# A 32-token tiling for small experts, chosen by nested branches, in a mixture-of-experts layer

### What does this kernel compute?

```python
def swiglu(h, w1, w3, w2):
    return (jax.nn.silu(h @ w1) * (h @ w3)) @ w2

def moe_swiglu(h, router, w1, w3, w2):
    logits = (h @ router).astype(jnp.float32)
    top_val, top_idx = lax.top_k(logits, TOP_K)              # TOP_K = 2
    top_w = jax.nn.softmax(top_val, axis=-1)
    combine = jnp.sum(jax.nn.one_hot(top_idx, N_EXPERTS, dtype=jnp.float32) * top_w[..., None],
                      axis=-2).astype(h.dtype)
    y = jnp.zeros_like(h)
    for e in range(N_EXPERTS):                               # N_EXPERTS = 8
        y = y + combine[..., e:e + 1] * swiglu(h, w1[e], w3[e], w2[e])
    return y
# w1[e], w3[e]: (1024, 3584); w2[e]: (3584, 1024)
```

### What was edited?

A fifth tiling, a lone tile of width 32 (`H` without a full tile), is put ahead of the others, so an expert with at most 32 tokens takes it. The hand-made loop `experts`, in which the counts were asked for one after the other and each body ended in its own jump back to the start of the loop, is replaced by the language's counted loop with nested `If`/`Else` that halve the list of tilings at each step. TensorE's wait for the expert's tokens now stands ahead of the branches, and VectorE's sums into the accumulator stand once, behind them.

```diff
-TILINGS = [(G, False, "G"), (P, True, None), (P + H, True, "H"), (2 * P, True, "F")]
+TILINGS = [(H, False, "H"), (G, False, "G"), (P, True, None), (P + H, True, "H"), (2 * P, True, "F")]
...
-        def experts(eng, name, body):
-
-
-
-            only = bass.OrderedEngineSet([eng.engine])
-            at = nc.alloc_registers(f"{name}_expert", engines=only)
-            nc.regs_mov(at, 0)
-            nc.br(f"{name}_experts", engines=only)
-            with nc.body(f"{name}_experts", valid_engines=only):
-                e = nc.snap(at, min_val=0, max_val=NE - 1)
-                count = eng.value_load(cnt[0:1, bass.ds(e, 1)], min_val=0, max_val=LAT)
-                for i, tiling in enumerate(TILINGS):
-                    asks = nc.cur_bb
-                    if i < len(TILINGS) - 1:
-                        eng.br_lt(count, tiling[0] + 1, on_true=f"{name}_tiling_{i}", on_false=f"{name}_over_{i}")
-                        nc.switch_bb(f"{name}_tiling_{i}", parent=asks)
-                    body(e, Tiling(*tiling))
-                    nc.regs_alu(at, at, 1, op=ALU.add)
-                    ends = nc.cur_bb
-                    last = f"{name}_last_{i}" if i < len(TILINGS) - 1 else f"{name}_end"
-                    eng.br_lt(at, NE, on_true=f"{name}_experts", on_false=last)
-                    if i < len(TILINGS) - 1:
-                        nc.switch_bb(last, parent=ends)
-                        eng.br(f"{name}_end")
-                        nc.switch_bb(f"{name}_over_{i}", parent=asks)
-            nc.switch_bb(f"{name}_end")
+        def by_count(eng, count, body, lo=0, hi=len(TILINGS) - 1):
+
+            if lo == hi:
+                body(Tiling(*TILINGS[lo]))
+                return
+            mid = (lo + hi) // 2
+            with eng.If(count < TILINGS[mid][0] + 1):
+                by_count(eng, count, body, lo, mid)
+            with eng.Else():
+                by_count(eng, count, body, mid + 1, hi)
...
-                pe.wait_ge(sem("hTe_ready"), e + 1)
                 if not v.p:
                     pe.sem_inc(sem("turned_p"), 4)
...
-            experts(pe, "pe", expert)
+            with pe.Fori(0, NE) as e:
+                count = pe.value_load(cnt[0:1, bass.ds(e, 1)], min_val=0, max_val=LAT)
+                pe.wait_ge(sem("hTe_ready"), e + 1)
+                by_count(pe, count, lambda v: expert(e, v))
...
-            experts(act, "act", expert)
+            with act.Fori(0, NE) as e:
+                count = act.value_load(cnt[0:1, bass.ds(e, 1)], min_val=0, max_val=LAT)
+                by_count(act, count, lambda v: expert(e, v))
...
+            with dve.Fori(0, NE) as e:
+                count = dve.value_load(cnt[0:1, bass.ds(e, 1)], min_val=0, max_val=LAT)
+                by_count(dve, count, lambda v: expert(e, v))
                 for t in range(2):
                     dve.wait_ge(sem("sc_psum"), e * 2 + t + 1)
                     for half in range(2):
                         part = acc[:, t, half * 512:half * 512 + 512]
                         dve.tensor_tensor(part, part, ps[:, (4, 6)[t] + half, :], ALU.add).then_inc(sem("acc_added"), 1)
                 dve.wait_ge(sem("acc_added"), e * 4 + 5)
...
-            experts(dve, "dve", expert)
```

More of the change, by code:

```diff
@@ L1748, in expert @@
                            .then_inc(sem("fin_v"), 1)
+            dve.wait_ge(sem("ex_ready"), 1)
+            then(dve.tensor_tensor(ex[:, :, :], ex[:, :, :], sel[:, :, 0:NE], ALU.mult))
+            then(dve.tensor_reduce(den[:, :], ex[:, :, :], AX.X, ALU.add))
+            then(dve.reciprocal(dinv[:, :], den[:, :]))
+            then(dve.tensor_tensor(wgt[:, :, 0:NE], ex[:, :, :], bc(dinv[:, :].unsqueeze(2), [P, 2, NE]), ALU.mult))
+            dve.wait_ge(sem("hAll_a"), KD // 2)
+            with dve.Fori(0, NE) as e:
+                count = dve.value_load(cnt[0:1, bass.ds(e, 1)], min_val=0, max_val=LAT)
+                by_count(dve, count, lambda v: expert(e, v))
                 for t in range(2):
```

### Where does the old version spend its time?

The page is one execution under the profiler, slowest core; times in us unless marked ns, Lnnn a source line. Parts: engine busy times, 40 slices in busy tenths (PEclk is TensorE's granted clock), DMA queues, the critical chain, the costliest instruction groups (busy, mean ns, idle before and its releaser), DMA issues.

```text
span 2285.8 us, 25525 instructions
## 1 busy us (share of the span) xinstructions
PE 2018.9 (88%) x10115; PEld 1293.7 (57%) x10116; DVE 728.1 (32%) x1156; ACT 563.1 (25%) x930; POOL 17.8 (1%) x24
## 2 busy tenths in 40 slices
PE   6999999996999999799998778777777877999896
PEld 4767666685777778676798412222222222665685
DVE  1037642223222223427533200000000002654685
ACT  2115331104222222314332200000000001553573
POOL 0000000000000000000000000000000000000000
PEclk8999999998999999899998899999999999999898
DMA  7740003131544532230053599999999999776693
GB/s 303 273 143 19 1 1 110 56 110 68 186 171 148 203 136 97 76 99 31 1 166 129 204 409 405 410 405 407 408 405 410 405 409 361 261 245 218 223 373 123
DMA packets 182027, 491.96 MB, mean 215 GB/s; under 512 B 8706, under 2 KB 76712, under 8 KB 175784
## 3 DMA queue, kind: packets, MB, share of 16 engines
q1 hardware_dynamic: 179888, 488.14, 57.3%
q10 hardware_dynamic: 2040, 2.41, 0.3%
HBM read 489.48 MB, written 1.05 MB: 215 GB/s over the span
## 4 chain that ended last, share of the span: by engine, by line
PE 68%; DMA 25%; DVE 3%; ACT 2%; issue 1%; SPq 0%; DVEq 0%; ACTq 0%
DMA ring<-in_moe_w 23%; PE ps L909 7%; PE ps L606 6%; PE ps L819 5%; PE ps L928 5%; PE ps L742 4%; PE ps L958 4%; PE ps L796 4%; PE ps L771 4%; PE ps L799 4%; PE ps L800 4%; PE ps L714 3%; PE ps L755 2%; PE ps L754 2%; PE ps L753 2%; PE ps L693 2%
## 5 line engine op out<-in xcount | busy, mean ns | idle before, releaser
L928 PE MATMUL ps<-ring,R_mem 128*64 128x512 f32 (+3 forms) x2048 | 355.3, 505 | 85.5 <-DMA ring<-in_moe_w 82.5
L928 PEld LDWEIGHTS ps<-ring,R_mem 128*64 128x64 f32 (+1 forms) x2048 | 111.1, 131 | 313.9 <-DMA ring<-in_moe_w 171.3
L1691 DVE TENSOR_TENSOR e_parts<-ring,e_parts 128x2048 fp32r<-128x2048 f32 x84 | 192.0, 2291 | 90.8 <-ACT e_parts L1253 90.5
L969 PE MATMUL ps<-ring 128*64 128x512 f32 (+1 forms) x896 | 178.1, 551 | 45.2 <-DMA ring<-in_moe_w 40.0
L1253 ACT ACTIVATE e_parts<-ring 128x2048 fp32r<-128x2048 f32 x84 | 160.5, 1916 | 131.1 <-PE ps L928 53.7
L1709 DVE TENSOR_TENSOR R_mem<-R_mem,ps 128x512 f32<-128x512 f32 (+2 forms) x28 | 16.4, 586 | 536.2 <-PE ps L928 536.2
L909 PE MATMUL ps<-e_parts,he_parts 128*128 128x512 f32 x672 | 167.2, 404 | 15.2 <-DVE e_parts L1691 15.2
L909 PEld LDWEIGHTS ps<-e_parts,he_parts 128*128 128x128 f32 x672 | 126.9, 193 | 51.0 <-DVE e_parts L1691 17.6
L796 PE MATMUL ps<-hT_hi,w_parts 128*128 128x512 f32 x352 | 139.9, 397 | 9.3 <-DMA ring<-in_dense_w 5.7
L969 PEld LDWEIGHTS ps<-ring 128*64 128x64 f32 (+1 forms) x896 | 47.4, 129 | 168.5 <-issue 88.0
L799 PE MATMUL ps<-hT_lo,w_parts 128*128 128x512 f32 x352 | 138.4, 393 | 0.0
(11 more groups left out here) (254 smaller groups left out, 2458.6 us busy)
## 6 DMA issues: line engine op xcount, KB each, us to landing
ring<-in_moe_w SPq DMA_DIRECT2D x336, 1024.0 KB, 13.2
ring<-in_w_ada SPq DMA_DIRECT2D x48, 1024.0 KB, 7.1
ring<-in_dense_w SPq DMA_DIRECT2D x33, 1024.0 KB, 10.3
ring<-in_w_in SPq DMA_DIRECT2D x22, 1024.0 KB, 7.4
ring<-in_w_out SPq DMA_DIRECT2D x8, 1024.0 KB, 6.8
ring<-in_w_o_mla SPq DMA_DIRECT2D x8, 512.0 KB, 3.6
ring<-in_w_o_gqa SPq DMA_DIRECT2D x8, 512.0 KB, 4.7
ring<-in_w_in SPq DMA_DIRECT2D x4, 768.0 KB, 8.0
```

What stands on the lines that cost most here:

```text
L928: mm = pe.matmul(ps[v.width * c:v.width * c + v.width, v.up_t[m] + half, at:at + wide], hTe[:, k, v.at:v.at + v.width], w[:, kk * cols + c ...
L969: mm = pe.matmul(ps[v.width * cc:v.width * cc + v.width, v.y_t_bank, 0:n], gT_t(i)[:, v.width * c:v.width * c + v.width], w[:, at + cc * n ...
L1691: dve.tensor_tensor(e_parts[:, j % 3, 1, :], ring[x_slot(j)][:, 0:2048], e_parts[:, j % 3, 0, :], ALU.subtract).then_inc(sem("x_lo"), 1)
```

### What were the times without the change?

| | before |
|---|---|
| median of 3 runs | 2287.52 us |
| lowest, highest | 2285.58, 2287.59 us |
| the profiled execution, its own time | 2287.59 us |
| its span in the profile | 2285.8 us |
| PE, DVE, ACT busy | 2018.9, 728.1, 563.1 us |
| mean granted TensorE clock | 0.968 |
| HBM read | 489.48 MB, 215 GB/s over the span |

### What was predicted before the run?

The prediction took DMA to bound the first six experts of the last layer, but not the last two, where PE was about 95% busy. It summed 2287.5 + 0 (PE work saved) + 1 (jumps) = 2288.5 us, range 2281 to 2296 us.

### Faster or slower?

New time over old: 1.0369, so slower.

The changed kernel takes 2371.61 us (median of 4 runs, 2367.51 to 2373.7) against 2286.68 us for the kernel before in the same comparison: a ratio of 1.0369, 95% interval 1.0352 to 1.0387. It is slower by 85 us.

What follows compares the result with a forecast made beforehand.

Steps and rivals of the forecast that it cites:

- The jumps cost 0.5 us each.: At the last two experts' entries and the end: one more jump each, up to 0.52 us apiece, adding about 1 us.
- The six narrow experts are limited by DMA, so PE's time there is free.: First six experts of the last layer: 108.2 us of weight DMA each at 407 GB/s, PE busy 79 of 100 us.
- the 0 us that I put on these experts: First six experts: shorter PE work before a slot is freed gains nothing, as five further loads are under way.
- My own slow case: Three more 0.5 us jumps per place, and DMA dry for a microsecond or two: about 2294 us; slower by over 0.2%: 0.15.
- The 32-wide tiling takes up to 38 us of PE work from each small expert.: Those of the first six experts with at most 32 tokens: PE work some 48 us against 86 us, bytes unchanged.
- The last two experts stay as they are.: Last two experts: not limited by DMA (237 and 287 GB/s), PE busy about 95%, matmuls unchanged.
- The gain that I priced at up to 8 us: Last two stages: granted clock rising from 0.98 and 0.95 to 1.00, giving 2280 us; faster by over 0.2%: 0.10.

### Why was the prediction wrong?

**The main cause.** The changed kernel is 85 us slower because TensorE's instructions no longer stay loaded. In one round of the expert loop with the 64-wide body it touches 9 blocks of 256 instructions, counting the block behind each stretch of code that it enters, and it keeps 8. The trace shows 9 block loads in each round, none before the change, and a stand of 17 us at the entry of the second to seventh expert. In a program that ran the same instructions, 256 never executed instructions more between two jump targets moved the round from 8 blocks to 9 and the time from 2293.5 to 2380.7 us. The Trainium skill ("Runtime: NRT & Kernel Launch", section "Instruction fetch mechanics") says that TensorE's instruction memory holds 2048 instructions and is filled in blocks of 256; by that, eight blocks, and the measured edge agrees. It also says that prefetch is purely sequential and that a taken branch out of the current window of two blocks forces a load; there the measurement differs and decides: with the hand-made loop kept and only the unused 32-wide body added, TensorE jumped nine blocks back and six ahead in every round, and the rounds of the second to sixth expert loaded none. Whether the block given up is the one loaded first or the one unused for longest was not told apart.

**"The jumps cost 0.5 us each."** The prediction counted about 1 us for jumps in all. This is the step that failed. I took the price of a jump from the longest piece that the trace of before showed at a branch, 0.52 us on VectorE, and counted about one more jump at three places. Near jumps are indeed that cheap: three extra trees of branches on TensorE, put into the kernel before, left the time at 2286.2 against 2286.1 us. Far jumps to loaded blocks are cheap too: with 8 blocks in a round they showed as 0.48 us at the second expert's entry. But the price depends on whether the target's block is loaded, which no row of before could show, since its round touched 5 blocks. After the change a round has three far jumps (to the loop's end, to the head, to the body), and each finds its block gone; together they take 16.9 to 17.3 us.

**"The six narrow experts are limited by DMA, so PE's time there is free."** Right as a description, with a bound that I left out, so the 0 us that I put on these experts failed with it. The ring's six slots are six loads under way, which land after 13.2 us. The stand outlasts them, and TensorE must finish a slab behind it before the next load can start: SyncE's queue waited 23.0 us for a slot. The DMA rate falls from about 407 GB/s to 5. A round takes 122.7 us in place of 108.1. Five such rounds are 73 of the 85 us. The rest is 3.6 us at the first entry and 8.9 us at the entry of the seventh expert. My own slow case had the right place, a boundary at which DMA runs dry, but "a microsecond or two" for all in place of 14.6 us for each.

**"The 32-wide tiling takes up to 38 us of PE work from each small expert."** It took nothing: no expert has 32 tokens or fewer in these inputs, and all counts of matmuls are as before. I had asked what the new body would do where it runs and not what it does where it never runs. There it separates the head of the loop from the 64-wide body by six blocks. With that body added to the hand-made loop the kernel took 2292.1 us, 6 us more than before; with the new loop and no 32-wide body it took 2290.1 us, 4 us more. Each has 7 blocks in a round. The two together have 9 and cross the limit.

**"The last two experts stay as they are."** Inside them, yes: 238 and 290 GB/s and PE at 95 to 97% busy, as before. The gain that I priced at up to 8 us, a full granted clock from lighter work ahead of them, had no lighter work to come from.

**What stays open.** One far jump to a block that isn't there cost 3.4 to 3.6 us at the first entry, with the weight DMA idle; three make about 11 of the 17 us. While weight loads were under way it cost more: with the new loop and no 32-wide body, the second expert's entry had only the loop's end to load, and TensorE stood for 6.21 us. Three of that size would make about 18 us, so no further cause is needed for the 17. That the instruction blocks queue behind the weight loads is a likely reason and was not shown.

### What carries over to other kernels?

In a loop with large bodies, count the blocks that one round touches: every stretch of code between far jumps (jumps over whole bodies), plus the block behind it. Code that never runs counts by what it pushes apart. An engine that "has room" may only be late by as much as the transfers already under way cover, here about 13 us; and a change of control flow is checked first by the instruction queue's number of transfers, which was 73 before and 126 after.

### What was not expected of the hardware?

- The edge is sharp, and beyond it everything is lost: 8 blocks in a round, one load in five rounds; 9 blocks, 9 loads in each. That fits giving up the oldest block in a loop that is one block too long.
- The eight places are not fixed by the block's number modulo 8: with the unused body in the hand-made loop (7 or 8 blocks in a round) blocks 47 and 55 were kept at the same time.
- The stand also costs clock. Stretches right after the second expert's entry, in the kernel after and then in the one before:

```profile
1406.70:1411.20 4.50, 4.50 (x22) 2.59 (x24) 0.00 (x0) 0.00 (x0) 0.00 (x0) 0.50 0.01 4
1411.20:1416.00 4.80, 4.80 (x44) 3.05 (x42) 0.00 (x0) 0.38 (x1) 0.00 (x0) 0.93 0.93 317
```

```profile
1493.00:1497.50 4.50, 4.50 (x42) 2.88 (x44) 2.25 (x5) 0.38 (x1) 0.00 (x0) 1.00 1.05 390
```

After 17 us without a matmul the granted clock is 0.50, the lower level of 1.2 GHz, and 22 matmuls run in 4.5 us where 42 did. By these counts, 32 matmuls take 5.6 us in place of 3.6, an estimate: the first free slot, and with it the next load, comes about 2 us later.
